# Causal masks added in PSUM by VectorE instead of by TensorE matmuls, and another order of work at the start of the attention stage

**Trace summary.** The page is one execution under the profiler, slowest core; times in us unless marked ns, Lnnn a source line. Parts: engine busy times, 40 slices in busy tenths (PEclk is TensorE's granted clock), DMA queues, the critical chain, the costliest instruction groups (busy, mean ns, idle before and its releaser), DMA issues. The chain is left out here.

```text
span 1347.1 us, 18979 instructions
## 1 busy us (share of the span) xinstructions
PE 1270.7 (94%) x6472; PEld 923.3 (69%) x6472; DVE 689.8 (51%) x1177; ACT 508.3 (38%) x989; POOL 580.0 (43%) x533
## 2 busy tenths in 40 slices
PE   6997999989968899999999999998899999999998
PEld 5775867868745455666656666565788888888875
DVE  3577975867836575666666666334231212222122
ACT  6523332352124445555555554534331212212121
POOL 5436246171537556454664533359412222223112
PEclk9997999999976899999999999999999999999999
DMA  8457043250155331414324121763453231323121
GB/s 276 134 34 243 33 149 125 75 200 16 65 178 124 73 86 25 107 29 104 80 55 104 31 56 38 200 181 115 154 174 116 63 126 63 125 63 119 53 82 40
DMA packets 143046, 138.61 MB, mean 103 GB/s; under 512 B 57797, under 2 KB 113318, under 8 KB 141414
## 3 DMA queue, kind: packets, MB, share of 16 engines
q1 hardware_dynamic: 135654, 113.83, 30.1%
q0 software_dynamic: 4624, 14.93, 3.9%
q10 hardware_dynamic: 2672, 8.65, 2.2%
HBM read 99.95 MB, written 46.78 MB: 109 GB/s over the span
## 5 line engine op out<-in xcount | busy, mean ns | idle before, releaser
L1989 DVE TENSOR_REDUCE mx<-mb 128x1 f32<-128x512 f32 (+2 forms) x320 | 191.2, 605 | 160.1 <-PE mb L1774 107.9
L1894 ACT ACTIVATE prob<-sc 128x512 f32<-128x512 f32 (+1 forms) x320 | 167.7, 534 | 121.2 <-PE sc L1810 74.1
L2660 PE MATMUL m<-w_gate,q2a 128*128 128x512 f32 x768 | 180.0, 394 | 0.3 <-POOLq L2636 0.3
L994 DVE SCALAR_TENSOR_TENSOR acc<-aT,cols,acc 128x512 f32<-128x512 f32 x232 | 163.0, 752 | 8.5 <-DVE yn L1074 0.7
L2660 PEld LDWEIGHTS m<-w_gate,q2a 128*128 128x128 f32 x768 | 144.1, 189 | 30.0 <-POOLq L2636 0.5
L2832 DVE SCALAR_TENSOR_TENSOR shared<-m,rq,g_post 128x512 f32<-128x512 f32 x32 | 22.6, 747 | 252.8 <-POOL rq L2630 252.8
L1209 PE MATMUL mm<-big,w_in 128*128 128x512 f32 x576 | 138.6, 398 | 0.8 <-ACTq L708 0.5
L1209 PEld LDWEIGHTS mm<-big,w_in 128*128 128x128 f32 x576 | 108.0, 189 | 27.0 <-issue 2.6
L2008 DVE TENSOR_TENSOR run<-run,prob 128x512 f32<-128x512 f32 (+3 forms) x168 | 97.1, 578 | 16.6 <-ACT prob L1894 10.5
L2766 ACT ACTIVATE junk<-m 128x512 bf16<-128x512 f32 x32 | 19.1, 597 | 213.5 <-PE m L2660 213.5
L2660 PE MATMUL m<-big,k2a 128*128 128x512 f32 x384 | 95.1, 397 | 1.6 <-issue 1.6
(11 more groups left out here) (360 smaller groups left out, 2468.4 us busy)
## 6 DMA issues: line engine op xcount, KB each, us to landing
xraw<-in_xT SPq DMA_DIRECT2D x17, 512.0 KB, 3.9
LAT<-in_cache_ckv SPq DMA_DIRECT2D x128, 64.0 KB, 2.2
k2a<-Y SPq DMA_DIRECT2D x16, 512.0 KB, 4.9
shared<-in_x SPq DMA_DIRECT2D x16, 512.0 KB, 4.2
out_y<-shared SPq DMA_DIRECT2D x16, 512.0 KB, 2.9
xtok<-in_x ACTq DMA_DIRECT2D x14, 512.0 KB, 5.0
shared<-QT SPq DMA_DIRECT2D x7, 768.0 KB, 6.2
xT<-in_xT POOLq DMA_DIRECT2D x16, 256.0 KB, 4.7
```

Of the source, the lines that this page charges most:

```text
L994: dve.scalar_tensor_tensor(out, src, dw[:, c, k:k + 1], part, ALU.mult, ALU.add).then_inc(s["conv"], 1)
L1894: act.activation(prob[:, n % RING, q0:GROUP], sc[n % BANKS][:, q0:GROUP], ACT.Exp).then_inc(s["exp"], 1)
L1989: dve.reduce_max(mx[:, g % 2, t % TILES, c:c + 1], mb[k % MAX_BANKS][:, 0:w], AXX).then_inc(s["max_out"], 1)
L2660: last = pe.matmul(out, w(pw_, k), x(px, k), start=(k == 0 and q == 0), stop=(k == n - 1 and q == 2))
```

**Timings so far.**

| what | value |
| --- | --- |
| time, median of 3 runs (lowest to highest) | 1347.88 us (1347.8 to 1349.2) |
| time of the profiled execution, and its span | 1348.91 us, 1347.1 us |
| busy over the whole span: TensorE, VectorE, ScalarE, GpSimd | 94%, 51%, 38%, 43% |
| mask matmuls of the maxima (L1778), of the scores (L1812) | 128 and 128 |
| VectorE: maxima (L1989), additions to the running sum (L2008) | 191.2 us x320, 97.1 us x168 |
| idle time of TensorE's loads and matmuls that a maximum ended (430 to 845 us) | 10.3 us and 3.4 us |

**Computes.**

```python
Q_BLOCK = 128
def block(args):
    qa_b, qr_b, qp_b = args
    s = mla_scores(qa_b, qr_b, ckv, krope)
    s = jnp.where(pos[None, :] <= qp_b[:, None], s, -jnp.inf)
    p = jax.nn.softmax(s, axis=-1).astype(ckv.dtype)
    return jnp.einsum('bhqk,bkr->bqhr', p, ckv)
```

**Change tried.** The mask matmuls and their bfloat16 tiles go. VectorE adds the float32 mask to the 128 x 128 diagonal block in PSUM: for the maxima just before it reduces that bank (with a wait for its own addition), for the scores with a transposed mask in a new step `cover`, on whose semaphore ScalarE's exponential then waits. In VectorE's list `cover(n)` stands after the maximum and after the addition of unit n - 2. The transposed mask is made once by TensorE and ScalarE. At the start the first group's row of maxima is transposed right after its four maxima and copied by ScalarE ahead of the operands of groups 2 and 3; VectorE's `first_add` of groups 2 and 3 comes between maxima; the first score follows 12 maxima instead of 14; and after each of maxima 4 to 11 TensorE makes three unit transposes into a bank whose content is not used.

```diff
--- before.py
+++ after.py
@@ -1450,7 +1450,7 @@

         ident, rden, den_rows = keep["ident"], keep["rden"], keep["den_rows"]
         NT = SEQ // P
-        RING, BANKS, MAX_BANKS, ACCS, LEAD, FIRST_LEAD, LATE = 20, 3, 2, 6, 32, 14, 2
+        RING, BANKS, MAX_BANKS, ACCS, LEAD, FIRST_LEAD, LATE = 20, 3, 2, 6, 32, 12, 2
         DIM = NOPE + ROPE


@@ -1467,7 +1467,7 @@
         den = sb("den2", [P, GROUP])
         ones = sb("ones32", [P, ROPE])
         olo, olo_0, ost = sb("olo", [VDIM, 2, GROUP]), sb("olo_0", [VDIM, GROUP]), sb("ost", [VDIM, 2, GROUP])
-        ident_b, mask_b, mask_f = sb("ident_b", [P, P], BF16), sb("mask_b", [P, P], BF16), sb("mask_f", [P, P])
+        mask, mask_t = sb("mask", [P, P]), sb("mask_t", [P, P])
         table = sb("table", [1, DEC_BATCH * N_PAGES], I32)
         qraw, kraw, qrot = first_raw(keep)
         qsum = prob[0:DIM, RING - GROUPS:RING, :].rearrange("p g n -> p (g n)")
@@ -1485,6 +1485,11 @@
         def cut(g, kt):

             return max(0, kt - TILES * groups[g][1]) * P
+
+        covered = {}
+        for n, (g, kt) in enumerate(units):
+            if kt >= TILES * groups[g][1]:
+                covered[n] = len(covered) + 1


         batches = [(g, k0, min(k0 + 8, TILES * (G + 1))) for g, (h, G) in enumerate(groups) for k0 in range(0, TILES * (G + 1), 8)]
@@ -1541,7 +1546,7 @@
                 steps.append(("max", m))
                 m += 1
                 if m == max_end[maxima[m - 1][0]]:
-                    waiting.append((m + 2, n + 2, maxima[m - 1][0]))
+                    waiting.append((m + 2 if n or m > TILES else m, n + 2, maxima[m - 1][0]))
                 while waiting and (m >= waiting[0][0] or n >= waiting[0][1]):
                     steps.append(("row", waiting.pop(0)[2]))
             while waiting and n >= waiting[0][1]:
@@ -1564,7 +1569,7 @@
         run = ctx.enter_context(nc.psum_tensor("run", [P, GROUP], F32))
         sc = [ctx.enter_context(nc.psum_tensor(f"sc{i}", [P, GROUP], F32)) for i in range(BANKS)]
         pv = [ctx.enter_context(nc.psum_tensor(f"pv{i}", [P, GROUP], F32)) for i in range(2)]
-        s = {n: sem(n) for n in ("const", "masks", "init", "ones_c", "first_add", "first_hi", "first_lo", "rot", "raw_q", "raw_k", "raw_r", "hi", "lo", "table",
+        s = {n: sem(n) for n in ("const", "turned", "mask_t", "covered", "masked", "init", "ones_c", "first_add", "first_hi", "first_lo", "rot", "raw_q", "raw_k", "raw_r", "hi", "lo", "table",
                                  "gather", "stage3", "bank", "max_out", "act_out", "top", "score", "exp", "begin", "add_d", "taken", "add_p", "comb",
                                  "value", "olo", "ost", "den_out")}
         row_ld = [sem(f"row_ld{i}") for i in range(GROUPS)]
@@ -1594,7 +1599,7 @@
         with nc.Block() as block:
             @block.sync
             def _(sp):
-                sp.dma_start(mask_f[:, :], a["causal"]).then_inc(s["const"], 16)
+                sp.dma_start(mask[:, :], a["causal"]).then_inc(s["const"], 16)

                 def load_raw(h):
                     if h > 1:
@@ -1762,7 +1767,7 @@
                     return mb[k % MAX_BANKS]

                 def maximum(m):
-                    g, t, c, w, diagonal = maxima[m]
+                    g, t, c, w, _ = maxima[m]
                     h, G = groups[g]
                     if h == 0:
                         pe.wait_ge(s["first_hi"], 2 * G + 2)
@@ -1771,12 +1776,10 @@
                         if h < 3:
                             pe.wait_ge(rope_ld[h - 1], 16)
                     out = bank(("max", m))[:, 0:w]
-                    ins = pe.matmul(out, q2[h % 3][0:DIM, 0, t * P:(t + 1) * P], k2[h % 3][0:DIM, 0, c * GROUP:c * GROUP + w], start=True, stop=not diagonal)
-                    if diagonal:
-                        if m == 0:
-                            pe.wait_ge(s["masks"], 2)
-                        ins = pe.matmul(out[:, w - P:w], ident_b[:, :], mask_b[:, :], start=False, stop=True)
+                    ins = pe.matmul(out, q2[h % 3][0:DIM, 0, t * P:(t + 1) * P], k2[h % 3][0:DIM, 0, c * GROUP:c * GROUP + w], start=True, stop=True)
                     ins.then_inc(s["bank"], 1)
+                    if TILES <= m < FIRST_LEAD:
+                        keep_turning(pe, sc[2], ident, 3)

                 def row(g):

@@ -1804,12 +1807,11 @@
                         pe.wait_ge(s["exp"], n - BANKS + 1)
                     out = sc[n % BANKS][:, q0:GROUP]
                     keys, rows = slice(kt * P, (kt + 1) * P), slice(G * GROUP + q0, (G + 1) * GROUP)
-                    diagonal = kt >= TILES * G
+                    if n == 1:
+                        pe.wait_ge(s["mask_t"], 1)
                     pe.matmul(out, k2[h % 3][0:DIM + 1, 0, keys], q2[h % 3][0:DIM + 1, 0, rows], start=True, stop=False)
                     pe.matmul(out, k2[h % 3][0:DIM, 1, keys], q2[h % 3][0:DIM, 0, rows], start=False, stop=False)
-                    ins = pe.matmul(out, k2[h % 3][0:DIM, 0, keys], q2[h % 3][0:DIM, 1, rows], start=False, stop=not diagonal)
-                    if diagonal:
-                        ins = pe.matmul(out[:, 0:P], mask_b[:, :], ident_b[:, :], start=False, stop=True)
+                    ins = pe.matmul(out, k2[h % 3][0:DIM, 0, keys], q2[h % 3][0:DIM, 1, rows], start=False, stop=True)
                     ins.then_inc(s["score"], 1)

                 def values(b):
@@ -1846,6 +1848,9 @@
                         maximum(n)
                     elif kind == "row":
                         row(n)
+                        if n == 0:
+                            pe.wait_ge(s["const"], 16)
+                            pe.transpose(sc[1][:, 0:P], mask[:, :], ident[:, :]).then_inc(s["turned"], 1)
                     elif kind == "score":
                         scores(n)
                     elif kind == "value":
@@ -1884,7 +1889,10 @@
                 def exps(n):
                     g, kt = units[n]
                     q0 = cut(g, kt)
-                    act.wait_ge(s["score"], n + 1)
+                    if n in covered:
+                        act.wait_ge(s["covered"], covered[n])
+                    else:
+                        act.wait_ge(s["score"], n + 1)
                     if n == RING - GROUPS:
                         act.wait_ge(s["first_lo"], 2 * GROUPS)
                     if n >= RING:
@@ -1944,11 +1952,12 @@
                         act.activation(olo_0[:, P:], pv[g % 2][VDIM:P, P:], ACT.Copy).then_inc(s["olo"], 1)

                 first_hi(0)
-                act.activation(ident_b[:, :], ident[:, :], ACT.Copy).then_inc(s["masks"], 1)
-                act.wait_ge(s["const"], 16)
-                act.activation(mask_b[:, :], mask_f[:, :], ACT.Copy).then_inc(s["masks"], 1)
-                for g in range(1, GROUPS):
-                    first_hi(g)
+                first_hi(1)
+                row(0)
+                act.wait_ge(s["turned"], 1)
+                act.activation(mask_t[:, :], sc[1][:, 0:P], ACT.Copy).then_inc(s["mask_t"], 1)
+                first_hi(2)
+                first_hi(3)

                 pending = []
                 for kind, n in steps:
@@ -1965,7 +1974,7 @@
                         if n in begin_at:
                             begin(begin_at[n])
                         pending = []
-                    elif kind == "row" or kind == "den":
+                    elif kind == "den" or kind == "row" and n > 0:
                         pending.append((kind, n))
                     elif kind == "value" and last_batch[batches[n][0]] == n:
                         pending.append((kind, batches[n][0]))
@@ -1983,9 +1992,15 @@
                     dve.tensor_tensor(qsum[:, c], qraw[0:DIM, c], qrot[0:DIM, c], ALU.add).then_inc(s["first_add"], 1)

                 def maximum(m):
-                    g, t, c, w, _ = maxima[m]
+                    g, t, c, w, diagonal = maxima[m]
                     k = bank_job[("max", m)]
                     dve.wait_ge(s["bank"], k + 1)
+                    if diagonal:
+                        if m == 0:
+                            dve.wait_ge(s["const"], 16)
+                        block = mb[k % MAX_BANKS][:, w - P:w]
+                        dve.tensor_tensor(block, block, mask[:, :], ALU.add).then_inc(s["masked"], 1)
+                        dve.wait_ge(s["masked"], sum(1 for x in maxima[:m + 1] if x[4]))
                     dve.reduce_max(mx[:, g % 2, t % TILES, c:c + 1], mb[k % MAX_BANKS][:, 0:w], AXX).then_inc(s["max_out"], 1)

                 def tops(g):
@@ -1995,6 +2010,15 @@
                     if g > 1:
                         dve.wait_ge(s["bank"], bank_job[("row", g - 2)] + 1)
                     dve.reduce_max(top[:, g % 2, :], mx[:, g % 2, :, 0:G + 1], AXX).then_inc(s["top"], 1)
+
+                def cover(n):
+
+                    g, kt = units[n]
+                    block = sc[n % BANKS][:, cut(g, kt):cut(g, kt) + P]
+                    dve.wait_ge(s["score"], n + 1)
```

(14 more changed lines are left out.)

**Effect.** New time over old: 1.0133, so slower.

The changed kernel takes 1364.5 us (median of 4 runs, 1362.8 to 1366.0) against 1347.9 us: a ratio of 1.0133, 95% interval 1.0111 to 1.0154. It is slower, where 1337 us was forecast, and outside the range of 1321 to 1352 us.

A forecast was written before the change was run, and what follows sets the result against it. The prediction took TensorE to set the pace in the middle of the attention stage, unless VectorE then holds it up. It summed 1347.9 - 31 (mask matmuls) + 25 (new waits) - 5 (start) = 1337 us, range 1321 to 1352.

The forecast's parts named there:

- mask matmuls off TensorE: Attention stage: removing 256 mask matmuls takes 31 us off TensorE, 3.9 us a head.
- new waits for VectorE: At the diagonals, VectorE's additions make TensorE wait: 3.8 us a head, 30 us over eight heads, of which 25 kept.
- start: Start of the attention stage: transposes between maxima and an earlier first score gain 5 us, 2 of order and 3 of clock.
- what comes off TensorE there comes off the time: Middle of the attention stage: TensorE, busy 59.74 of 60 us, sets the pace, unless VectorE then holds it up.
- the 0.12 us read from one place of the timeline: TensorE's cost per mask: third matmul to second one after takes 0.60 us with a mask between, against 0.48 without.
- The condition that the prediction named for the other side: Additions wait behind maxima at other diagonals too; a head loses 5 us, not 3.1: 1357 us; slower by over 0.2%: 0.22.
- the 3 us of clock: Start of the stage: TensorE, at 0.57 of its clock from 416 to 430 us, gains 3 us through transposes between maxima.
- the 2 us of order: Start of the stage: the new order, with an earlier first score, gains 2 us.

**Why the prediction was wrong.**

It forecast 1347.9 - 31 (mask matmuls off TensorE) + 25 (new waits for VectorE) - 5 (start) = 1337 us. Measured by the ratios of runs that differ in one part each, on 1347.9 us: -12.5 without the mask matmuls, then +34 for the additions with the old start (27 by the lengths of the attention stage in the two traces), then -3.5 for the new start, which lies within the intervals; together +18, as the ratio of the change has it. Below, a head is the time of one of the eight heads in the middle of the stage, read from one trace of each kernel.

**The step that failed: "what comes off TensorE there comes off the time".** It was read from TensorE's busy share, 59.74 of 60 us in the middle of the attention stage. With the 256 mask matmuls left out and nothing in their place the kernel took 1335.3 us, a ratio of 0.9907: 12.5 us, not 31, or 1.47 us a head of 56.5, not 3.9. Two things lie in the gap.
- VectorE was already a second pace-setter. With its reductions and sums cut to 4 columns a head of the kernel before fell by 1.0 us with all its mask matmuls in place, and TensorE's waits for a maximum were gone. These waits stood in the table of the kernel before (10.3 us of its weight loads, 3.4 us of its matmuls); the prediction put them at nothing. And with VectorE cut so, the masks were worth 2.95 us a head; with VectorE's full work, 1.47. Half of what TensorE saves comes back as waits: without the masks its weight loads waited 13.1 us for maxima from 550 to 790 us, with them 3.8 us.
- The price of a mask was smaller than the 0.12 us read from one place of the timeline: 0.092 us by the length of a head with VectorE out of the way, 0.103 us by TensorE's busy time. That is 24 to 26 us for 256; the times of the two kernels, 1332.2 and 1312.3 us, lie 20 us apart.

A busy share near 100% says that no gap was recorded, not that nothing else sets the pace: with VectorE's work cut to 4 columns TensorE read 60.00 of 60 us, and a head was still 1.0 us shorter. The Trainium skill, page "Trainium Kernel Development and Optimization", section "Performance Expectations", calls matmul busy time a bad metric for how close a kernel is to roofline, because matmuls are pipelined; the trace agrees, with 99.6% and 100% busy at heads of 56.5 and 55.5 us.

**The new waits came, at about the forecast size, but in part by luck.** The forecast gave 25 us, 3.1 us a head, for VectorE being full at the diagonals of the scores; between no masks at all (55.07 us) and the change (57.90 us) lie 2.83 us. That VectorE's load costs time is shown: with the running sums of the diagonal units cut to 4 columns, 3.8 us less work for VectorE, a head of the change fell by 1.03 us. But the forecast placed it at the scores' diagonals, and more than half of it, 1.67 us a head, comes with the additions for the maxima (57.18 us with them, 55.51 us with the maxima unmasked), most of which stand elsewhere. The exponentials' waits for their masks are not needed for the loss: with as many additions on a tile that nobody waits for, a head took 57.95 us. Those additions still stood ahead of the reductions, so the runs do not separate what an addition costs as load from what it costs by making the reduction behind it late.

**The start was forecast to gain 5 us; alone it gained nothing that can be measured, and with the additions the first stretch grew.** The change's order of the start alone, with the masks on TensorE, gave a ratio of 0.9995 (0.9973 to 1.0017). With the masks on VectorE the stretch up to the first head's denominators grew from 108.3 to 116.7 us, and to 115.2 us with the old order of the start. The maxima run ahead by up to 32 units, and most of that lead is built up here: this stretch has 32 masked maxima and 16 masked scores, a later head 16 and 16, and VectorE's work in it rose by 12.8 us. The stretch of before and of after (length, busy time of TensorE, its loads, VectorE, ScalarE, GpSimd, granted clock, DMA share, GB/s):
```profile
402.80:511.00 108.20, 97.75 (x406) 57.63 (x406) 65.28 (x123) 48.04 (x89) 66.21 (x40) 0.86 0.40 91
```
```profile
399.40:516.10 116.70, 99.54 (x383) 58.83 (x383) 78.10 (x171) 47.94 (x88) 66.00 (x40) 0.85 0.37 84
```
TensorE's idle time rose from 10.5 to 17.2 us (length less busy), with the granted clock almost the same on average (0.86 and 0.85); how the rest splits between clock and waits was not tried.

The main cause of the outcome, then: the change moves 60 us of busy time to an engine that already held the stage up by 1 us a head, to take off TensorE what was worth 1.5 us a head there. The additions cost 2.8 us in each later head, and 7 us in the first stretch (108.0 us without any mask, 115.2 us with the additions and the old start, one trace each). The condition that the prediction named for the other side, a loss of 5 us a head to new waits, was not met; the loss was smaller and the gain much smaller. (The 1357 us of that case leave out not only the 3 us of clock but also the 2 us of order; with these the sum is 1355 us.)

**What to carry to other kernels.**

Before work is moved off the engine that reads as busiest, leave it out with nothing in its place and time that: it is the most that the move can bring. Then make the receiving engine's work small; if the time falls, that engine sets the pace too, and part of what it is given comes back as time: here 2.8 us a head for 7.7 us of additions. And ask whether the work is needed at all: a softmax shift only has to bound the scores, so that leaving the mask out of the maxima, on either engine, gave 1340.5 us and, with the new start, 1337.2 us (their intervals overlap); this holds as long as the looser bound lets no row underflow.

**What the runs showed of the hardware.**

An addition on VectorE with both inputs in SBUF can stand still for as long as a GpSimd operation runs. With the additions put on SBUF tiles alone (1496 us), the timeline has:
```profile
695.65 4.53 POOL L1691 TENSOR_TENSOR shared<-shared 32x2048 f32<-32x2048 f32 x1
...
696.00 4.33 DVE L2001 TENSOR_TENSOR aside<-aside,mask 128x128 f32<-128x128 f32 x1
...
700.45 0.27 DVE L2019 TENSOR_TENSOR aside<-aside,mask_t 128x128 f32<-128x128 f32 x1
```
The addition takes 4.33 us beside GpSimd's and ends 0.15 us after it (695.65 + 4.53 = 700.18, 696.00 + 4.33 = 700.33); the next, of the same shape, takes 0.27 us alone. With one input in PSUM the same shape took 0.28 us on average. The Trainium skill, page "SBUF — State Buffer", section "Who interferes with whom", states that an operation of VectorE with two SBUF inputs contends with a GpSimd operation that reads SBUF; its section "Summary: rules for kernel authors" adds that the second one to issue blocks until the first ends. The trace agrees, with these rows.

With the additions, TensorE's granted clock falls at places where it did not before. From 490 to 500 us, where TensorE's work now has gaps (columns: length, busy time of TensorE, its loads, VectorE, ScalarE, GpSimd, granted clock, DMA share, GB/s), before and then after:
```profile
490.00:500.00 10.00, 9.80 (x51) 6.23 (x51) 6.30 (x14) 4.95 (x11) 1.07 (x1) 1.00 0.03 7
```
```profile
490.00:500.00 10.00, 8.22 (x26) 5.05 (x28) 6.96 (x18) 2.51 (x7) 0.00 (x0) 0.66 0.04 9
```
A clock of 0.66 is a mean of both levels, 1.2 and 2.4 GHz, over this stretch. What such a fall costs can be read from two heads of the change, with the same 253 matmuls and the same work of VectorE:
```profile
516.14:575.66 59.52, 56.32 (x253) 33.98 (x254) 43.24 (x101) 30.59 (x59) 31.34 (x20) 0.97 0.29 67
575.66:633.56 57.90, 54.70 (x253) 33.63 (x254) 43.24 (x101) 30.54 (x60) 31.37 (x20) 1.00 0.31 72
```
At a mean clock of 0.97 the head took 1.6 us longer. Such heads came once in the trace of the change, once in that of the change with the old start (59.51 us at 0.97) and twice with the additions on a tile that nobody waits for (59.52 and 59.54 us at 0.97), and in none of the heads of the kernel before. Why the clock falls in one head and not in the next is not shown.
